# Projection stage: x and memory loaded a second time turned, 1/rms spread on TensorE by ones times a diagonal and applied on VectorE

### Which function is being tuned?

```python
def rmsnorm(x, g):
    xf = x.astype(jnp.float32)
    r = lax.rsqrt(jnp.mean(xf * xf, axis=-1, keepdims=True) + EPS)
    return (xf * r).astype(x.dtype) * g
...
    u, q, qm, kvc, kvs, kvw, gn, gb = split_cols(rmsnorm(x, p["norm1_g"]) @ p["w_in"])
...
    kv = (rmsnorm(mem, p["mem_norm_g"]) @ p["w_mem_kv"]).reshape(b, m, 2, MEM_HEADS, HEAD_DIM)
```

### What does the change do?

The host lays out a second copy of x and of memory, with the model dimension on the partitions (`x_turned`), and the kernel loads that beside the plain copy, into the place of `xn`. The eight turns of each tile are gone. For tiles 1 to 6 VectorE makes a diagonal matrix of 1/rms (`ident` times `rinv`), TensorE multiplies a matrix of ones by it (`spread_root`), so that each partition of a PSUM bank holds the tile's 1/rms along its columns, and VectorE forms `hT` in eight instructions per tile as turned x times gain times that bank. Tile 0 is different: its `hT` is first turned x times gain alone (`gained`), its projection runs on that, ScalarE applies 1/rms as the scale of the four copies out of PSUM, and VectorE multiplies `hT` of tile 0 by the spread 1/rms afterwards (`rooted`), for the later readers. The product for tile n+1 is issued behind the first chunk of tile n. The order of loads is new as well: gains, turned tile 0 and the first weight chunk come first, and turned tiles and plain x are put between the other loads.

```diff
--- before.py
+++ after.py
@@ -149,6 +149,10 @@
     f = {}
     f["x_all"] = np.concatenate([a["x_prompt"][0], a["x_sample"].reshape(NS * TS, D)], 0)
     f["mem"] = a["mem_prompt"][0]
+    turned = np.zeros((NT + 2, 128, D), np.float32)
+    for n, rows in enumerate([f["x_all"][128 * t:128 * t + ROWS[t]] for t in range(NT)] + [f["mem"][0:128], f["mem"][128:256]]):
+        turned[n, :, 0:KD * len(rows)] = rows.reshape(len(rows), KD, 128).transpose(2, 1, 0).reshape(128, -1)
+    f["x_turned"] = turned
     w = a["w_in"][0]
     q0, qm0, c0, s0, w0, gn0, gb0 = 256, 768, 1024, 1280, 1536, 1792, 1816
     q = w[:, q0:qm0].reshape(D, 2, 4, HD).transpose(0, 2, 1, 3).reshape(D, 512)
@@ -298,7 +302,7 @@
         w_u_at = cursor[0]
         w_u = take(KD, 256)
         mem = take(2, D)
-        xn = take(2, D)
+        xT = take(2, D)
 
         zt = arena[:, oT_at:oT_at + 2 * WTOK].rearrange("p (b n) -> p b n", b=2)
         zsq = take(D)
@@ -308,6 +312,7 @@
         desc_b = take(BIASL // 2, dt=I32).bitcast(BF16)
         asc_b = take(CMPL // 2, dt=I32).bitcast(BF16)
         rel97 = take(8, 128, dt=BF16)
+        diag = rel97.rearrange("p a b -> p (a b)").bitcast(F32).rearrange("p (s n) -> p s n", s=4)[:, 0:2]
         assert cursor[0] <= 53000 - 8 * SHIFTS
         mem_at, zsq_at, gain_at = 44454, 48550, 49574
         at_words = [mem_at + BIASL * h for h in range(6)] + [zsq_at + 256, gain_at]
@@ -355,7 +360,10 @@
         s_dve = sem("s_dve")
         s_pool = sem("s_pool")
         s_root = sem("s_root")
+        s_gc = sem("s_gc")
+        s_xT = [sem(f"s_xT{n}") for n in range(7)]
         s_xn = sem("s_xn")
+        s_fix = sem("s_fix")
         s_tp = sem("s_tp")
         s_hT = sem("s_hT")
         s_zp = sem("s_zp")
@@ -463,20 +471,37 @@
                     sp.dma_start(src(n), from_).then_inc(s_x[n], 16)
 
 
+                def load_turned(n):
+                    r = rows_of(n)
+                    if n >= 2:
+                        sp.wait_ge(s_hT, n - 1)
+                    sp.dma_start(xT[:, n % 2, 0:KD * r], i["x_turned"][n, :, 0:KD * r]).then_inc(s_xT[n], 16)
+
+                w = i["w_tok"].rearrange("(k p) n -> p k n", p=128)
+
+                def load_w_tok(c):
+                    a, b = CH[c]
+                    sp.dma_start(w_tok[:, :, a:b], w[:, :, a:b]).then_inc(s_wtok[c], 16)
+
+                sp.dma_start(gain_cols, i["gain_cols"]).then_inc(s_gc, 16)
+                load_turned(0)
+                load_w_tok(0)
                 load_x(0)
+                for dst, name in ((ident, "c_ident"), (cols[:, 0:5], "c_cols"), (iota32, "c_iota32")):
+                    sp.dma_start(dst, i[name]).then_inc(s_const, 16)
                 load_x(1)
-                for dst, name in ((ident, "c_ident"), (gain_cols, "gain_cols"), (cols[:, 0:5], "c_cols"),
-                                  (iota32, "c_iota32")):
-                    sp.dma_start(dst, i[name]).then_inc(s_const, 16)
+                load_turned(1)
+                load_w_tok(1)
                 for part in range(3):
                     sp.dma_start(rel_rest[32 * part:32 * part + 32], i["rel_bias"]).then_inc(s_rel, 16)
-                w = i["w_tok"].rearrange("(k p) n -> p k n", p=128)
-                for c, (a, b) in enumerate(CH):
-                    sp.dma_start(w_tok[:, :, a:b], w[:, :, a:b]).then_inc(s_wtok[c], 16)
+                for c in range(2, 4):
+                    load_w_tok(c)
                 sp.dma_start(gain_rows, i["gain_rows"].partition_broadcast(128).rearrange("p a n -> p (a n)")
                              ).then_inc(s_gain, 16)
                 for n in range(2, 7):
                     load_x(n)
+                for n in range(2, 4):
+                    load_turned(n)
                 sp.dma_start(w_mem, i["w_mem"].rearrange("(k p) n -> p k n", p=128)).then_inc(s_wmem, 16)
                 sp.dma_start(w_u, i["w_u"].rearrange("(k p) n -> p k n", p=128)).then_inc(s_wmem, 16)
                 sp.dma_start(desc_b[0:97].bitcast(I32), i["c_dist_desc"]).then_inc(s_oh, 16)
@@ -484,6 +509,7 @@
 
                 sp.dma_start(out_ws[:, 0:508], i["cache_win"][:, 4:512]).then_inc(s_cp, 16)
                 sp.dma_start(out_ps[:, 0:11], i["state_pool"][:, 4:15]).then_inc(s_cp, 16)
+                load_turned(4)
                 for n in range(NT):
                     r = ROWS[n]
                     z = zt[0:r, n % 2]
@@ -500,6 +526,8 @@
                     sp.dma_start(oc, z[:, 1024:1280]).then_inc(s_zo[n % 2], 16)
                     sp.dma_start(os_[:, 0:128], z[:, 768:896]).then_inc(s_zo[n % 2], 16)
                     sp.dma_start(os_[:, 128:256], z[:, 1280:1408]).then_inc(s_zo[n % 2], 16)
+                    if n < 2:
+                        load_turned(5 + n)
                 sp.wait_ge(s_zn, NT + 2)
                 sp.wait_ge(s_ze, 22)
                 sp.dma_start(out_mp.rearrange("(m p) c -> p m c", p=128), zm).then_inc(s_mo, 16)
@@ -536,7 +564,6 @@
             def _(act):
                 link = linked(act, s_act, [0])
                 act.wait_ge(s_ones, 2)
-                act.wait_ge(s_const, 64)
                 for n in range(7):
                     r = rows_of(n)
                     act.wait_ge(s_x[n], 16)
@@ -560,7 +587,11 @@
                         if n == NT - 1 and c < 3:
                             continue
                         act.wait_ge(s_zp, 4 * n + c + 1)
-                        act.activation(zt[0:r, n % 2, a:b], bank(2 + c)[0:r, 0:b - a], ACT.Copy).then_inc(s_ze, 1)
+                        if n == 0:
+                            act.wait_ge(s_xn, 1)
+                            act.activation(zt[0:r, 0, a:b], bank(2 + c)[0:r, 0:b - a], ACT.Copy, scale=rinv[0:r, 0:1]).then_inc(s_ze, 1)
+                        else:
+                            act.activation(zt[0:r, n % 2, a:b], bank(2 + c)[0:r, 0:b - a], ACT.Copy).then_inc(s_ze, 1)
 
                 def evacuate_mem(m):
                     act.wait_ge(s_zp, 21 + m)
@@ -642,24 +673,40 @@
                 dve.memset(ones, 1.0).then_inc(s_ones, 1)
                 dve.memset(eps, EPS).then_inc(s_ones, 1)
                 dve.memset(rel_parts[96:97], NEG).then_inc(s_r97, 1)
-                dve.wait_ge(s_const, 64)
 
                 def norm(n):
                     r = rows_of(n)
                     dve.wait_ge(s_root, n + 1)
                     link(dve.reciprocal(rinv[0:r, n:n + 1], root[0:r, n:n + 1]))
                     if n >= 2:
-                        dve.wait_ge(s_tp, 2 * n - 2)
-                    dve.tensor_scalar(xn[0:r, n % 2], src(n), rinv[0:r, n:n + 1], None, ALU.mult).then_inc(s_xn, 1)
+                        dve.wait_ge(s_tp, n - 1)
+                    if n == 0:
+                        dve.wait_ge(s_const, 48)
+                    dve.tensor_scalar(diag[0:r, n % 2, 0:r], ident[0:r, 0:r], rinv[0:r, n:n + 1], None, ALU.mult).then_inc(s_xn, 1)
+
+                def gained(n):
+                    dve.wait_ge(s_xT[n], 16)
+                    dve.wait_ge(s_gc, 16)
+                    dve.tensor_tensor(dstT(n), xT[:, n % 2].rearrange("p (k t) -> p k t", k=KD),
+                                      g1c.unsqueeze(2).to_broadcast([128, KD, 128]), ALU.mult).then_inc(s_hT, 1)
+
+                def rooted(n):
+                    dve.wait_ge(s_zp, 4)
+                    dve.wait_ge(s_tp, n + 1)
+                    dve.tensor_tensor(dstT(n), dstT(n), bank(n % 2)[:, 0:128].unsqueeze(1).to_broadcast([128, KD, 128]),
+                                      ALU.mult).then_inc(s_fix, 1)
 
                 def to_hT(n):
                     r = rows_of(n)
                     g = g1c if n < NT else gmc
-                    for h in range(2):
-                        dve.wait_ge(s_tp, 2 * n + h + 1)
-                        dve.tensor_tensor(dstT(n)[:, 4 * h:4 * h + 4], bank(h)[:, 0:4 * r].rearrange("p (a b) -> p a b", a=4),
-                                          g[:, 4 * h:4 * h + 4].unsqueeze(2).to_broadcast([128, 4, r]),
-                                          ALU.mult).then_inc(s_hT, 1)
+                    dve.wait_ge(s_tp, n + 1)
+                    dve.wait_ge(s_xT[n], 16)
+                    if n == 2:
+                        dve.wait_ge(s_fix, 1)
+                    for k in range(KD):
+                        ins = dve.scalar_tensor_tensor(dstT(n)[:, k], xT[:, n % 2, r * k:r * k + r], g[:, k:k + 1],
+                                                       bank(n % 2)[:, 0:r], ALU.mult, ALU.mult)
+                    ins.then_inc(s_hT, 1)
 
                 def head_norm(n):
                     r = rows_of(n)
@@ -675,10 +722,16 @@
                     link(dve.tensor_tensor(zh, zh, ri16[0:r, 0:heads].unsqueeze(2).to_broadcast([r, heads, HD]), ALU.mult))
                     dve.tensor_tensor(z, z, g, ALU.mult).then_inc(s_zn, 1)
 
+                gained(0)
                 norm(0)
-                for n in range(1, 7):
+                norm(1)
+                to_hT(1)
```

(33 more changed lines are left out.)

### Where does the old version spend its time?

How to read it: one execution, slowest core, us unless ns; L and a number is a source line. 1 busy time by engine, 2 the same in 40 slices (tenths; PEclk the granted TensorE clock), 3 DMA queues, 4 the chain that set the end, 5 groups by cost and what they waited for, 6 DMA issues and landing times.

```text
span 1895.2 us, 40017 instructions
## 1 busy us (share of the span) xinstructions
PE 1738.0 (92%) x16117; PEld 1000.8 (53%) x16117; DVE 545.6 (29%) x1355; ACT 335.8 (18%) x736; POOL 453.4 (24%) x522
## 2 busy tenths in 40 slices
PE   7997886688899999969999999999999999999992
PEld 3545773344588886533445673555563445443441
DVE  2222014266111111362323131313232323222225
ACT  3232222265200000001111111111111111111110
POOL 1113537376100003311212222222212122222220
PEclk9997977798899999969999999999999999999996
DMA  8207867440421103146999999999999999999986
GB/s 303 100 31 236 301 188 245 160 158 1 178 79 56 56 22 117 45 185 270 416 426 420 422 416 420 420 424 422 415 423 408 422 423 419 423 420 409 426 356 243
DMA packets 84034, 535.54 MB, mean 283 GB/s; under 512 B 19552, under 2 KB 43584, under 8 KB 71009
## 3 DMA queue, kind: packets, MB, share of 16 engines
q1 hardware_dynamic: 62921, 493.44, 64.6%
q0 software_dynamic: 14544, 32.03, 5.0%
q10 hardware_dynamic: 6512, 9.33, 1.5%
HBM read 518.32 MB, written 28.39 MB: 288 GB/s over the span
## 4 chain that ended last, share of the span: by engine, by line
PE 53%; DMA 2%; DVE 0%; SPq 0%; issue 0%; POOLq 0%; POOL 0%; ACT 0%
PE psum L2851 35%; PE psum L2877 18%; DMA arena<-y_of 1%; DMA arena<-scr_h,arena 1%; PE psum L2861 0%; DVE arena L2841 0%; SPq L2689 0%; DMA y_of<-arena 0%; SPq L2687 0%; DVE arena L2781 0%; POOLq L2648 0%; POOL arena L2718 0%; ACT arena L2767 0%; POOLq L2722 0%; POOLq L2718 0%
## 5 line engine op out<-in xcount | busy, mean ns | idle before, releaser
L2851 PE MATMUL psum<-arena 128*32 128x512 f32 x6144 | 668.9, 592 | 3.8 <-DVE arena L2781 2.2
L2851 PEld LDWEIGHTS psum<-arena 128*32 128x32 f32 x6144 | 249.0, 108 | 404.0 <-issue 401.1
L2877 PE MATMUL psum<-arena 128*32 128x256 f32 x6144 | 345.4, 378 | 0.0
L2877 PEld LDWEIGHTS psum<-arena 128*32 128x32 f32 x6144 | 252.0, 109 | 94.0 <-issue 9.8
L2806 DVE TENSOR_TENSOR arena<-psum,arena 128x512 f32<-128x512 f32 x96 | 66.4, 692 | 573.9 <-PE psum L2851 573.9
L2735 POOL DMA_INDIRECT y_of<-arena x96 | 96.9, 1009 | 473.0 <-ACT arena L2767 473.0
L2480 PE MATMUL psum<-arena 128*128 128x272 f32 x768 | 182.9, 396 | 1.8 <-PEq L231 1.8
L2480 PEld LDWEIGHTS psum<-arena 128*128 128x128 f32 x768 | 146.7, 191 | 35.5 <-issue 3.4
L2763 ACT ACTIVATE arena<-arena 128x256 f32<-128x256 f32 x96 | 40.1, 418 | 611.7 <-DVE arena L2808 611.7
L2714 POOL DMA_INDIRECT arena<-scr_h,arena x96 | 99.0, 1031 | 49.3 <-POOL arena L2710 28.5
L799 PE MATMUL psum<-arena 128*128 128x512 f32 (+1 forms) x256 | 90.7, 513 | 0.2 <-DVE arena L660 0.2
(11 more groups left out here) (365 smaller groups left out, 1485.7 us busy)
## 6 DMA issues: line engine op xcount, KB each, us to landing
arena<-in_w_gu SPq DMA_DIRECT2D x64, 4096.0 KB, 15.0
arena<-in_w_down SPq DMA_DIRECT2D x32, 4096.0 KB
arena<-in_w_gb SPq DMA_DIRECT2D x24, 512.0 KB, 3.5
arena<-y_of SPq DMA_DIRECT2D x8, 1024.0 KB, 15.1
arena<-in_cache_cmp SPq DMA_DIRECT2D x62, 128.0 KB, 4.3
arena<-in_cache_slc SPq DMA_DIRECT2D x60, 128.0 KB, 3.0
arena<-in_w_tok SPq DMA_DIRECT2D x3, 2048.0 KB, 12.8
arena<-in_x_all SPq DMA_DIRECT2D x8, 512.0 KB, 11.0
```

The lines of the kernel that those rows point to most:

```text
L2851: mm = pe.matmul(gu_bank(g)[32 * j:32 * j + 32].rearrange("p (h n) -> p h n", h=2), xgT[:, g, 32 * k:32 * k + 32], gu_w(slot)[:, part, :, ...
L2877: mm = pe.matmul(dn_half(g)[32 * j:32 * j + 32], actT[:, g, 32 * k:32 * k + 32], dn_w(slot)[:, part, 256 * j:256 * j + 256], start=(k == 0 ...
```

### How long did it take before?

| | before |
|---|---|
| time, median of 3 executions | 1891.73 us (1889.73 to 1892.1) |
| span of the profiled execution | 1895.2 us |
| TensorE busy over the span | 1738.0 us (92%) |
| VectorE, ScalarE, GpSimd busy | 545.6, 335.8, 453.4 us |
| chain that ended last | 53% TensorE, nearly all of it the expert loop (L2851 35%, L2877 18%) |
| mean DMA rate | 283 GB/s |

### What was expected?

The prediction took TensorE to bound the kernel where the change acts, with a barrier after it. 3 + 2.5 - 1.3, about 4 us saved, gave 1887.5 us, range 1883.5 to 1891.5.

### Did it help?

Run time went up by 0.89%.

| | before | after |
|---|---|---|
| time, median | 1891.91 us (4 executions, 1889.73 to 1896.29) | 1910.3 us (4 executions, 1906.65 to 1912.5) |
| ratio to before | | 1.0089, 95% interval 1.0071 to 1.0107 |
| span of the profiled execution | 1895.2 us | 1904.8 us |
| TensorE busy | 1738.0 us | 1731.4 us |
| VectorE, ScalarE, GpSimd busy | 545.6, 335.8, 453.4 us | 545.7, 335.7, 454.7 us |

The kernel is slower by 0.89%, some 17 us (the medians lie 18.4 us apart). TensorE is busy for 6.6 us less, and the other engines for as long as before: the loss is not more work. The two profiled executions lie 9.6 us apart, less than the medians: that of after is the fastest of its four executions (1906.65 us), that of before lies above its median.

The account below looks back on a forecast made before the run.

Parts of the forecast that it names:

- the start: Up to tile 1's projection: first projection at 10 us, 5.5 earlier; tile 1 at 36.5 instead of 39.48, 3 us saved.
- between the tiles: Tiles 2 to 5: a product of perhaps 0.3 us replaces turns of 0.9 between projections, saving about 2.5 us.
- the end: Last projection waits about 2 us for VectorE's eight pieces of tile 6, head turns hide 0.9: 1.3 us lost.
- The stall for the second weight chunk: At the start: the chunk comes at about 18.7 us, TensorE wants it at 17.4: 1.3 us of stall.
- The way to slower that the prediction named: At the start: second chunk and norms several microseconds late, pieces from PSUM cost double; about 1896 us; slower overall: 0.09.

### Why was the prediction wrong?

The prediction was 1887.5 us, 4 us faster (3 saved at the start, 2.5 between the tiles, 1.3 lost at the end). The kernel takes 1910.3 us, 0.89% slower.

**The main cause.** The products of ones for tiles 5 and 6 (`spread_root`) are issued behind a projection, where the old turns of these tiles were issued ahead of one. VectorE's pieces of these tiles (the eight instructions of `to_hT`) wait for them, and in VectorE's program the head norms of tiles 3 and 4 stand behind these pieces. In the changed kernel TensorE issued the product of tile 5 at 117.03 us and VectorE sat idle until 117.55, though the squares for tile 3's head norm had been ready since 114.11; the norm opened at 119.63 instead of 113.61. ScalarE's root and head copy, TensorE's head turns, the next copy-out and the next projection all hang on it, and it happens twice: TensorE waited 5.22 and 5.81 us for ScalarE's head copies, and the stretch from tile 4's projection to the product for `u` grew from 28.4 to 45.0 us. Three runs settle it. With only the two products moved ahead of the projections the kernel took 1895.36 us (ratio to before 1.0007, 0.9992 to 1.0022). With the products left late and only VectorE's order swapped it took 1895.58 us (ratio 1.0016, 1.0004 to 1.0028). And the old kernel, with nothing changed but that two tiles' turns came late, took 1910.67 us, as slow as the change. The Trainium skill's page "PSUM — Partial Sum Buffer", section "Engine vs sequencer instructions", says that the queues of ScalarE, VectorE and GpSimdE are strictly first in, first out; the trace agrees for VectorE, which left the ready norm standing from 114.11 us until the pieces of tile 5 were done.

**The step that failed: the end, put at 1.3 us lost, measured 16.6 us.** I saw that tile 6's product comes late and charged 1.3 us for it, as a wait of the last projection for VectorE's pieces; that wait was nearly right (1.38 us, once VectorE's order is swapped). I put at nothing what else stands behind the pieces in VectorE's program, the head norms with the chain that hangs on them, and I did not look at tile 5's product, which is late in the same way. From tile 4's projection to the product for `u` that cost 16.6 us. The size of the pieces was right: 2.16 us against an estimate of 2.

**Part of the loss is clock.** Behind the long waits TensorE ran at its lower level (granted 0.50 from 142 to 146 us; before, it had 1.00 through the head turns and projections). The head turns of tiles 2 and 3 and the projections of tiles 5 and 6 took, in order of time, 0.8, 1.5, 0.9 and 1.8 us longer than before, together some 5 of the 16.6 us. The Trainium skill's page "TensorE: Matmul & The Clock Gate", section "What's actually happening", knows two levels, 1.2 GHz when idle and 2.4 GHz when busy; the 0.50 agrees with the lower.

**The start, put at 3 us saved, gave 1.7, and then nothing.** The first projection began at 10.63 us (I said 10, having put 2.6 MB at 9 us by the transfer rates of before; added up as they stand, these rates give 10.3, and 19.6 instead of my 18.7 for the 6.2 MB up to the second weight chunk). Tile 1's began at 37.78, not 36.5, since x of tile 2 landed at 29.57 and not 28.5, and ScalarE copied out only behind all norms, as forecast. I had not reckoned with the clock: behind the wait of 1.87 us the first chunk took 8.80 us, where 7.11 is seen at full clock, which took the 1.7 back. With the copy-out of tile 0 moved ahead of three norms, and the products of tiles 5 and 6 ahead of the projections, that wait was gone, and tile 3's projection began 3.8 us earlier than before the change; the kernel took 1892.86 us (ratio 0.9992, 0.998 to 1.0003). The stall for the second weight chunk, put at 1.3 us, hardly came, because the first chunk ran slower than I assumed (8.99 us, not 6.9).

**Between the tiles, put at 2.5 us saved, lost about 0.5.** The turns of a tile had held TensorE 0.9 us, and the sum took 0.6 us off for each of four tiles. One of these, tile 2, was counted twice: its turns stood ahead of tile 1's projection, whose earlier start was already in the 3 us of the start. Where nothing else is waited for, the turns gave way to a product of 0.2 us (46.42 to 46.64). Ahead of tile 3's projection nothing was won: from the head turns to the projection it took 1.90 us before (85.01 to 86.91) and 1.90 us after (84.69 to 86.59). The projection waits there for a copy-out by ScalarE that itself waits for the head turns, and the old turns had filled that wait. Ahead of tile 4's projection it was 2.2 us against 1.9, and the product inside tile 3's projection took another 0.3. From tile 1's projection to tile 4's it took 71.7 us before (39.48 to 111.19) and 73.9 us after (37.78 to 111.73), 1.7 of them the slow first chunk. This stays with the order mended: with the products ahead the kernel is no faster than before.

**The way to slower that the prediction named was another one**: the second weight chunk and the norms several microseconds later than reckoned at the start, and pieces of double cost. The matmuls on the second chunk started at 20.21 us, where its landing was reckoned at 18.7, x of tile 2 came 1.1 us late, and the pieces did not cost double (2.16 us); the 16.6 us came from elsewhere.

### What carries over to other kernels?

When an instruction is issued later on one engine, look at its reader's queue, and ask which work stands behind that reader and who waits for it; the reader's own wait is the small part. Work on the busiest engine is worth taking away only where no wait lies under it: look at what the engine would wait for in the moment when the work is gone. To tell such an order from the cost of the new work, put the order alone into the old kernel.

### What did the runs show of the hardware that I had not expected?

A short wait can be paid twice on TensorE, and its length alone doesn't tell whether it is. Behind 0.83 us of idling at the same place the same chunk took 7.11 us in the changed kernel and 8.79 us in the run with the products of tiles 5 and 6 moved ahead: the granted clock fell in the second (0.57 from 86 to 90 us) and not in the first. Behind waits of 1.87 us (in the changed kernel) and 2.00 us (with the products moved ahead) a chunk of this shape took 8.8 us, but behind one of 2.22 us, in the run with VectorE's order swapped, 7.12 us at the full clock (1.00 from 121 to 128 us). The first chunk of the changed kernel, after 10.63 us without any matmul, also ran slow (8.99 us against 7.11); that trace's records of grants begin only at 14.4 us, so they don't tell at which level it began.
